# A transformer layer kernel on one Trainium2 core: new order of the projections and of the small work ahead of the attention

**Trace summary.** How to read it: one execution, slowest core, us unless ns; L and a number is a source line. 1 busy time by engine, 2 the same in 40 slices (tenths; PEclk the granted TensorE clock), 3 DMA queues, 4 the chain that set the end, 5 groups by cost and what they waited for, 6 DMA issues and landing times.

```text
span 1007.7 us, 14254 instructions
## 1 busy us (share of the span) xinstructions
PE 902.2 (90%) x5936; PEld 517.9 (51%) x5936; DVE 375.9 (37%) x985; ACT 213.2 (21%) x468; POOL 0.5 (0%) x5
## 2 busy tenths in 40 slices
PE   2599868997999999999959995889889999999994
PEld 0388634554555544555327883445455553555531
DVE  0376283634422232222233818364351232212323
ACT  1331325413111101111031133342221101111012
POOL 0000000000000000000000000000000000000000
PEclk9899978999999999999969998799979999999998
DMA  9998538934299999999993656660419999999971
GB/s 337 390 369 254 188 147 303 386 147 167 112 375 386 428 388 385 384 392 423 367 369 105 200 180 231 227 275 0 167 41 375 419 396 385 384 388 427 385 307 64
DMA packets 63102, 293.54 MB, mean 291 GB/s; under 512 B 2484, under 2 KB 12852, under 8 KB 50744
## 3 DMA queue, kind: packets, MB, share of 16 engines
q1 hardware_dynamic: 62880, 292.01, 73.4%
q10 hardware_dynamic: 152, 0.54, 0.2%
HBM read 291.49 MB, written 1.05 MB: 290 GB/s over the span
## 4 chain that ended last, share of the span: by engine, by line
PE 83%; DVE 8%; ACT 3%; DMA 2%; issue 2%; SPq 1%; DVEq 0%; ACTq 0%
PE bank L562 22%; PE bank L531 12%; PE bank L371 11%; PE bank L584 11%; PE bank L775 6%; PE bank L417 4%; PE bank L599 3%; DMA ring<-ada_w_in 2%; PE bank L518 2%; PE bank L381 2%; PE bank L492 1%; PE bank L720 1%; PE bank L507 1%; PE bank L446 1%; PE bank L573 1%
## 5 line engine op out<-in xcount | busy, mean ns | idle before, releaser
L562 PE MATMUL bank<-ring,arena 128*32 128x512 f32 x2048 | 226.0, 593 | 0.0
L562 PEld LDWEIGHTS bank<-ring,arena 128*32 128x32 f32 x2048 | 64.6, 110 | 143.0 <-issue 142.5
L531 PEld LDWEIGHTS bank<-sel,xn 128*128 128x128 f32 x512 | 124.2, 334 | 12.0 <-issue 11.7
L531 PE MATMUL bank<-sel,xn 128*128 128x128 f32 x512 | 128.3, 407 | 0.1
L371 PE MATMUL bank<-hT,ring 128*128 128x256 f32 x512 | 114.3, 385 | 2.7 <-ACT hT L897 2.7
L584 PE MATMUL bank<-ring,hidT 128*32 128x512 f32 x1024 | 113.2, 594 | 1.6 <-ACT hidT L925 1.6
L371 PEld LDWEIGHTS bank<-hT,ring 128*128 128x128 f32 x512 | 98.0, 193 | 20.0 <-issue 3.4
L1259 DVE SCALAR_TENSOR_TENSOR raw<-bank,wslot,grow 128x512 f32<-128x512 f32 x32 | 22.6, 748 | 156.6 <-PE bank L584 156.6
L417 PE MATMUL bank<-ring,scz 128*32 128x512 f32 x384 | 53.5, 685 | 22.6 <-DMA ring<-ada_w_in 22.6
L584 PEld LDWEIGHTS bank<-ring,hidT 128*32 128x32 f32 x1024 | 32.5, 110 | 69.8 <-issue 68.1
L1275 DVE TENSOR_TENSOR x<-bank,x 128x512 f32<-128x512 f32 x64 | 40.1, 684 | 66.6 <-PE bank L599 66.4
(11 more groups left out here) (237 smaller groups left out, 783.5 us busy)
## 6 DMA issues: line engine op xcount, KB each, us to landing
ring<-moe_w_gate_in SPq DMA_DIRECT2D x32, 2048.0 KB, 11.5
ring<-moe_w_up_in SPq DMA_DIRECT2D x32, 2048.0 KB, 11.8
ring<-moe_w_down_in SPq DMA_DIRECT2D x32, 2048.0 KB, 9.4
ring<-ada_w_in SPq DMA_DIRECT2D x24, 2048.0 KB, 14.0
ring<-w_in_in SPq DMA_DIRECT2D x8, 2048.0 KB, 17.9
ring<-w_out_in SPq DMA_DIRECT2D x4, 2048.0 KB, 13.7
ring<-cmp_k_w_in SPq DMA_DIRECT2D x2, 2048.0 KB, 14.5
ring<-cmp_v_w_in SPq DMA_DIRECT2D x2, 2048.0 KB, 8.5
```

The source lines that it names most:

```text
L531: last = mm(b[:, (k % 4) * P:(k % 4 + 1) * P], xn[:, t, k:D:KD], sel[:, t, :], start=(t == 0), stop=(t == TT - 1))
L562: last = mm(b[o:o + QUAD, :], xg[:, k, o:o + QUAD], w[j][:, k * CH:(k + 1) * CH], start=(k == 0), stop=(k == KD - 1))
```

**Old kernel.**

| what | value |
|---|---|
| time, median of 3 runs | 1009.12 us (1008.03 to 1010.51) |
| profiled execution, its own time | 1009.63 us |
| its span in the trace | 1007.7 us |
| PE busy | 902.2 us (90%) |
| DVE busy | 375.9 us (37%) |
| ACT busy | 213.2 us (21%) |
| granted PE clock, mean | 0.944 of full speed |
| chain of waits, share by engine | PE 83%, DVE 8%, ACT 3%, DMA 2%, issue 2% |
| layer 0: first projection starts / first score product | 47.13 us / 158.46 us |
| layer 1: first projection starts / first score product | 529.49 us / 642.95 us |

**Task.**

```python
mod = silu(c) @ ada_w[l] + ada_b[l]                  # 6 parts of 1024
h = rmsnorm(x, norm1_g[l]) * (1 + sc1) + sh1
p = h @ w_in[l]
xl, gl, qa, kc, vc, ksl, vsl, kwn, vwn, gate_lg, cv = split(p)
# recurrence: 4-tap conv, two gates, scan, gelu gate
xc = causal_dwconv(xl, lru_conv_w, lru_conv_b)
r, i = sigmoid(xc @ wa + ba), sigmoid(xc @ wx + bx)  # block diagonal
a = exp(8 * r * log_sigmoid(lam)); u = sqrt(1 - a*a) * i * xc
h_t = a_t * h_(t-1) + u_t;  y_lru = h * gelu(gl)
# attention: rotary q, kc, ks, kw; compressed keys from windows of 32 tokens
kcmp = gelu(blocks(rope(kc)) @ w1k) @ w2k;  vcmp = gelu(blocks(vc) @ w1v) @ w2v
y_att = g0 * att(q, kcmp, vcmp) + g1 * att(q, ks, vs) + g2 * att(q, kw, vw)
# convolution: 31 taps, layernorm, silu
v = cv[:256] * sigmoid(cv[256:]);  y_cnv = silu(layernorm(causal_dwconv(v)))
y = concat(rmsnorm(y_lru), rmsnorm(y_att), rmsnorm(y_cnv)) * out_norm_g
x = x + g1 * (y @ w_out[l]);  x = x + g2 * moe(rmsnorm(x) * (1 + sc2) + sh2)
```

**Patch.** PE projects the convolution, q, k and v, window and, last, the recurrence. The four rotations stand between the k, v and window projections, the sums and the block and key copies between the two halves of the recurrence's projection, modulation pieces among the compression. DVE does the rotations straight after the 31 taps, then the convolution's mean, the recurrence's 4 taps, the blocks, and only then the recurrence's gates and scan; the last norm of the convolution (`conv_rows`) moves into the attention of the first 128 tokens. The loads follow the order of use. `crs2` and `hidp` lie elsewhere in SBUF. The diff is cut: of the DVE part the removed blocks that come back further down are left out.

```diff
@@ -173,7 +173,7 @@
         "out_ready", "stored", "pool_steps")
 
 
-OWN = ("conv", "ada4", "lru", "ada5", "q", "kv", "win", "ada6", "ada7", "cmpk", "cmpv", "ada8", "ada9", "ada10",
+OWN = ("conv", "ada4", "q", "ada5", "kv", "win", "lru", "cmpk", "cmpv", "ada6", "ada7", "ada8", "ada9", "ada10",
        "ada11")
 
 
@@ -292,12 +292,12 @@
                             for i in range(4))
         tv = yT[:, 2:4, :]
         cu, cth, csq = (arena[:, 512 * i:512 * (i + 1)].rearrange("p (a b) -> p a b", a=2) for i in range(3))
-        crs, crs2 = arena[:, 1536:1792], arena[:, 1792:2048]
+        crs, crs2 = arena[:, 1536:1792], yT[:, 4, :]
         vcT = arena[:, 2048:2304]
         glg = arena[:, 2304:2816].rearrange("p (a b) -> p a b", a=2)
         lrs = arena[:, 2816:3072]
         posi = grow[:, 0:S].bitcast(i32)
-        hidp = arena[:, 2304:2304 + CMP_HID]
+        hidp = arena[:, 0:CMP_HID]
         lgp = arena[:, 2048:2048 + S]
         ropa, ropb = arena[:, 0:512], arena[:, 512:1024]
 
@@ -644,26 +644,57 @@
             mod_cols(0, 1)
             for l in range(L):
                 rows_to_hT(l, 0)
+                def rope(lo, hi):
+
+                    wait_drained(*{0: ("q", l, 0), 2: ("q", l, 1), 4: ("kcks", l), 6: ("kw", l)}[lo])
+                    b = dve_job("rope", l, lo)
+                    mm(b[:, 0:(hi - lo) * S], C("rot"), raw[:, lo:hi, :], start=True, stop=True)\
+                        .then_inc(q["dve_full"], 1)
+
                 arrived(l, "conv")
                 for h in range(2):
                     last = proj_ch(act_job("conv", l, h), l, "conv", h * D_CONV, 2).then_inc(q["act_full"], 1)
                 used["head", l, "conv"] = written["conv", l, 1]
                 modulation(l, 2, 0, l, "ada4")
-                arrived(l, "lru")
-                for h in range(2):
-                    last = proj_ch(act_job("lru", l, h), l, "lru", h * D_LRU, 2).then_inc(q["act_full"], 1)
-                used["head", l, "lru"] = written["lru", l, 1]
-                modulation(l, 2, 1, l, "ada5")
                 arrived(l, "q")
                 for h in range(2):
                     last = proj_ch(act_job("q", l, h), l, "q", h * 2 * P, 2).then_inc(q["act_full"], 1)
                 used["head", l, "q"] = written["q", l, 1]
+                modulation(l, 2, 1, l, "ada5")
                 arrived(l, "kv")
                 b = act_job("kcks", l)
                 proj_ch(b, l, "kv", 0, 1)
                 proj_ch(b, l, "kv", 2 * P, 1, at=S).then_inc(q["act_full"], 1)
                 proj_ch(act_job("vc", l), l, "kv", P, 1).then_inc(q["act_full"], 1)
-
+                rope(0, 2)
+                rope(2, 4)
+                arrived(l, "win")
+                proj_ch(act_job("kw", l), l, "win", 0, 1).then_inc(q["act_full"], 1)
+                rope(4, 6)
+                proj_tok(act_job("vs", l), l, "kv", 3 * P, P).then_inc(q["act_full"], 1)
+                used["head", l, "kv"] = written["vs", l]
+                rope(6, 7)
+                proj_tok(act_job("vwin", l), l, "win", P, P + 3 * NH).then_inc(q["act_full"], 1)
+                used["head", l, "win"] = written["vwin", l]
+                b = dve_job("conv_mean", l)
+                pe.wait_ge(q["conv_sum"], n("conv_sum"))
+                sum_rows(b, cacc, "dve_full")
+                arrived(l, "lru")
+                proj_ch(act_job("lru", l, 0), l, "lru", 0, 2).then_inc(q["act_full"], 1)
+                dup = C("dup").rearrange("p (a b) -> p a b", a=2)
+                pe.wait_ge(q["rope_ready"], n("rope_ready"))
+                for h in range(NKV):
+                    b = dve_job("blk", l, h)
+                    mm(b[:, 0:S], dup[:, h, :], raw[:, 4, :], start=True, stop=True)
+                    mm(b[:, S:2 * S], dup[:, h, :], vcT, start=True, stop=True).then_inc(q["dve_full"], 1)
+                for h in range(NKV):
+                    b = act_job("kcat", l, h)
+                    mm(b[:, :], dup[:, h, :], raw[:, 5:7, :], start=True, stop=True).then_inc(q["act_full"], 1)
+                proj_ch(act_job("lru", l, 1), l, "lru", D_LRU, 2).then_inc(q["act_full"], 1)
+                used["head", l, "lru"] = written["lru", l, 1]
+                b = act_job("conv_sd", l)
+                pe.wait_ge(q["conv_sq"], n("conv_sq"))
+                sum_rows(b, csq, "act_full")
                 pe.wait_ge(q["lru_conv"], n("lru_conv"))
                 for name in ("wa", "wx"):
                     b = act_job(name, l)
@@ -671,45 +702,7 @@
                     for ct in range(2):
                         last = mm(b[:, ct * S:(ct + 1) * S], w[:, ct, :], xc[:, ct, :], start=True, stop=True)
                     last.then_inc(q["act_full"], 1)
-                b = dve_job("conv_mean", l)
-                pe.wait_ge(q["conv_sum"], n("conv_sum"))
-                sum_rows(b, cacc, "dve_full")
-                proj_tok(act_job("vs", l), l, "kv", 3 * P, P).then_inc(q["act_full"], 1)
-                used["head", l, "kv"] = written["vs", l]
-                arrived(l, "win")
-                proj_ch(act_job("kw", l), l, "win", 0, 1).then_inc(q["act_full"], 1)
-                proj_tok(act_job("vwin", l), l, "win", P, P + 3 * NH).then_inc(q["act_full"], 1)
-                used["head", l, "win"] = written["vwin", l]
                 modulation(l, 3, 0, l, "ada6")
-                modulation(l, 3, 1, l, "ada7")
-
-                wait_drained("kw", l)
-                for lo, hi in ((0, 2), (2, 4), (4, 6), (6, 7)):
-                    b = dve_job("rope", l, lo)
-                    mm(b[:, 0:(hi - lo) * S], C("rot"), raw[:, lo:hi, :], start=True, stop=True)\
-                        .then_inc(q["dve_full"], 1)
-                b = act_job("conv_sd", l)
-                pe.wait_ge(q["conv_sq"], n("conv_sq"))
-                sum_rows(b, csq, "act_full")
-                b = act_job("lru_rms", l)
-                pe.wait_ge(q["lru_sq"], n("lru_sq"))
-                sum_rows(b, thr, "act_full")
-                mod_row(2, l)
-
-                pe.wait_ge(q["rope_ready"], n("rope_ready"))
-                dup = C("dup").rearrange("p (a b) -> p a b", a=2)
-                for h in range(NKV):
-                    b = act_job("kcat", l, h)
-                    mm(b[:, :], dup[:, h, :], raw[:, 5:7, :], start=True, stop=True).then_inc(q["act_full"], 1)
-                for h in range(NKV):
-                    b = dve_job("blk", l, h)
-                    mm(b[:, 0:S], dup[:, h, :], raw[:, 4, :], start=True, stop=True)
-                    mm(b[:, S:2 * S], dup[:, h, :], vcT, start=True, stop=True).then_inc(q["dve_full"], 1)
-                mod_cols(l, 3)
-                b = act_job("conv_rms", l)
-                pe.wait_ge(q["conv_sq2"], n("conv_sq2"))
-                sum_rows(b, csq, "act_full")
-
                 wait_drained("blk", l, 1)
                 b = act_job("cmp", l)
                 for name in CMP:
@@ -722,6 +715,7 @@
                 last.then_inc(q["act_full"], 1)
                 for name in CMP:
                     used["head", l, name] = written["cmp", l]
+                modulation(l, 3, 1, l, "ada7")
                 wait_drained("cmp", l)
                 for kv in range(2):
                     b = act_job("hidc", l, kv)
@@ -729,6 +723,7 @@
                         last = mm(b[:, m_ * 32:(m_ + 1) * 32], hidp[64 * kv:64 * kv + 64, m_ * P:(m_ + 1) * P],
                                   C("fold")[64 * kv:64 * kv + 64, :], start=True, stop=True)
                     last.then_inc(q["act_full"], 1)
+                mod_row(2, l)
                 wait_drained("hidc", l, 1)
                 b = act_job("kcmp", l)
                 w2 = W(l, "w2k").rearrange("p (a b) -> p a b", a=2)
@@ -743,12 +738,19 @@
                         last = mm(b[0:NCMP, h * HD:(h + 1) * HD], hidc[:, 1, m_, 16 * h:16 * h + NCMP],
                                   w2[:, m_, :], start=(m_ == 0), stop=(m_ == 1))
                 last.then_inc(q["dve_full"], 1)
+                mod_cols(l, 3)
+                b = act_job("lru_rms", l)
+                pe.wait_ge(q["lru_sq"], n("lru_sq"))
+                sum_rows(b, thr, "act_full")
                 b = dve_job("vblk", l)
                 wait_drained("vcmp", l)
                 rep = C("rep", NCMP).rearrange("p (a b) -> p a b", a=2)
                 for h in range(NKV):
                     last = mm(b[0:NH * NCMP, 0:HD], rep[:, h, :], vcmp[:, h, :], start=(h == 0), stop=(h == NKV - 1))
                 last.then_inc(q["dve_full"], 1)
+                b = act_job("conv_rms", l)
+                pe.wait_ge(q["conv_sq2"], n("conv_sq2"))
+                sum_rows(b, csq, "act_full")
                 wait_drained("kcmp", l)
                 wait_drained("kcat", l, 1)
                 wait_drained("vblk", l)
@@ -973,14 +975,21 @@
                 b = full()
                 A(cth, b[:, :], ACT.Tanh, scale=0.5).then_inc(q["act_free"], 1)
                 modulation(l, 2, 0)
-                evac(xlp[:, :, LRU_W - 1:])
```

(170 more changed lines are left out.)

**Estimate beforehand.** PE bounds the kernel except one stretch per layer, where it waits for DVE. Per layer, 14.0 us less 4.5 of remaining waits, plus 4 to 5 of clock, gives 14 us; 28 us for both, so 981 us, range 974 to 992.

**Outcome.** Change in run time: -3.7%.

The changed kernel takes 971.23 us (median of 4 runs, 969.55 to 973.5) against 1008.72 us for the kernel before (median of 4 runs, one more than above). The ratio is 0.9627, with a 95% interval of 0.9600 to 0.9654: 37 us are gone. The profiled execution has a span of 971.7 us, where the one before had 1007.7 us. It is the slowest of the four (973.5 us), so the spans differ by 36.0 us and the medians by 37.5. PE's mean clock went from 0.944 to 0.954, PE's busy time from 902.2 to 889.2 us, with the same 5936 product instructions; DVE and ACT do as much work as before.

The account below looks back on a forecast made before the run.

Parts of the forecast that it names:

- What bounds the stretch: Between the last projection and first score product of each layer, PE waits 14.03 of 38.00 us for late DVE.
- The waits that would remain: Per layer, PE still waits 3 to 4 us behind ACT's table loads and 1 us for DVE at the attention's start.
- The clock: Shorter gaps keep PE's clock up; a modulation piece (3.20 against 1.92 us) and neighbours give 3 to 5 us per layer.
- The sum and the range: 14 us per layer, 28 us for both layers; 981 us predicted, range 974 to 992 us.
- The strongest way to the other side: Ring's last modulation pieces arrive late in an earlier attention and ACT's list behind the gates holds PE; together 1014 us.
- What takes the waits away: Rotations and blocks in DVE's first idle time, under about 18 us of projections, and modulation pieces during the compression remove most waits.

**Why the prediction was wrong: the gain was 37 us, not 28.**

The main cause of the measured gain: ahead of the attention PE no longer waits for DVE's and ACT's tail, 22.0 us less idle time in the two layers. Beside that the same products took 13.1 us less busy time at a higher granted clock. Together that is 35.1 of the 36.0 us between the two traces. That such waits cost clock was shown by filling those of the old kernel with 17 products per layer that compute nothing: it ran in 994.06 us instead of 1008.41, with no order changed. Of the 13.1 us, 3.3 lie at a place where the clock's drop does not follow from these waits, so some 10 us are left for them.

- **What bounds the stretch: right.** The forecast held that PE bounds the kernel but for one stretch per layer, where it waits 14.0 us for DVE. In layer 0 of the old kernel the trace has eight waits there, 14.5 us, of which 1.5 are two waits on ACT. The four largest, 11.4 us, are all on DVE, for a bank that the first rotation still held (4.44), the last rotation (1.15), a bank that the blocks held (3.46) and the convolution's square (2.34). Layer 1 has the same eight, in a stretch of 38 us and not 37. One reading was short: the forecast put DVE's 11.46 us of idle time before the scan down to a table load on ACT. That load took 1.28 us; ahead of it ACT's list had the emptying of the second modulation piece's bank, at 120.66 us, for which it had waited on PE.
- **The waits that would remain: mis-sized.** The forecast left 4.5 us per layer: 3 to 4 behind ACT's list of tables and 1 at the start of the attention. Measured were 1.4 us and 1.3 us in layer 0, 2.7 together, and 1.4 and 1.6 in layer 1. ACT's list did have five table loads of 1.28 us ahead of the silu, between 122.04 and 136.85, as reckoned, but the square behind the silu was ready only 0.64 us after PE had run out of other products, since the second modulation piece, the gate row, the modulation columns and the recurrence's sum stood in between. With pieces, row and columns put back ahead of the compression the waits for ACT among the small products and for the convolution's square were 0.50, 1.01 and 1.41 us instead of 0.24, 0.33 and 0.64, and the kernel took 977.91 us, some 6 us more. The whole idle time of the stretch fell by 11.7 and 10.3 us, where the forecast had 9.5.
- **The clock: mis-sized, and read from the wrong product.** The forecast had 4 to 5 us per layer in its sum (3 to 5 where it argues for them), from one modulation piece at half clock, 3.20 us against 1.92, and its neighbours. PE's busy time fell by 6.9 and 6.2 us. But that piece gained nothing, it took 3.64 us in the new kernel. The time came back elsewhere: the compression's 64 products took 5.42 us in the old kernel and 3.66 in the new one (1.8 us), the three sums over channels 5.05 and 3.16 us (1.9), and a group of score products with the mask's product behind it, in the second half of the attention, 3.90 and 2.25 us (1.65). The last of these cannot be put down to the waits. The modulation pieces between took 1.92 us, so the clock had long been back; and with the waits gone but the recurrence projected second this group took 3.90 us again in both layers, while in a kernel where PE still waited 5.2 us for the convolution's square it took 2.25 in layer 0 (3.89 in layer 1). Without it the busy time fell by 5.2 and 4.6 us per layer, near the forecast, though not in the product that it had named, which is luck.
- **The sum and the range.** 28 us were forecast for both layers, 37 measured. The waits missed by 3 us (19 against 22.0) and the clock by 4 us (9 against 13.1), of which 3.3 are that group in the second half of the attention. A further 0.9 us lie outside the two stretches and 1.5 between the traces and the medians. All went the same way. The range ended at 974 us.
- **The strongest way to the other side did not come about.** The forecast's time for it, 1014 us, does not follow from its terms either: if the 14 us of each layer are eaten up, 1009 us are left. The last modulation weights, released only by the compression, were not late: no product of the attention waited for a transfer, although the profile has the DMA engines fully busy from 139.9 to 161.6 us (a share of 1.05). ACT's list behind the late gates held PE itself for 0.24 and 0.33 us.
- **What takes the waits away: right as far as it was tested, but not separated.** The forecast gave them to rotations and blocks in DVE's first idle time and to modulation pieces among the compression. The rotations do start there, at 90.1 us; the blocks come later, at 116.0, but still ahead of the scan. With the rotations alone moved the kernel took 1002.63 us, 6 us less. With key copies and blocks moved up on PE as well it took 997.12 us, 12 us less; on DVE the blocks still stood behind the scan, and PE waited 2.2 us for a bank that they held and 5.2 us for the convolution's square, whose sum stood ahead of the compression. With the recurrence projected second as of old but all else in the new order it took 973.65 us. So projecting the recurrence last, the first thing that the change does, is worth some 3 us, which the intervals do not tell from nothing. The last two kernels are 22 us apart. The modulation pieces among the compression were measured by themselves, 6 us. How the other 15 us divide between the blocks ahead of the scan on DVE, the compression ahead of both last norm sums, the root's place on ACT and the convolution's last norm was not run and stays open; with the blocks behind the scan, the sums' place alone could have let the compression start at most 6.3 us sooner in layer 0 (at 137.95 instead of 144.24).

The table loads that make ACT's tail so long last as long as the Trainium skill (ScalarE: Activation LUTs, "What ACT_TABLE_LOAD costs") says, about 1283 ns for each load; the trace agrees, with 1.28 us at every one. The section adds a drain of about 1380 ns for each switch of tables. The trace shows none: around the load at 122.04 us the next activation started 1.31 us after the one before it had ended.

**What to carry to other kernels.**

Where the engine that bounds a kernel waits for another one's tail, list what each of its next jobs truly needs, and put the jobs with ready inputs ahead of those that need the tail (here the blocks ahead of the scan, and the compression ahead of the norm sums, two moves that were not measured apart); then put the independent pieces between the small dependent products. Price the clock with the wait: look at every product between and after the waits until one takes its full-speed time again, and add those differences to the sum as an estimate (here 1.8 us in the compression and 1.9 us in the sums, in each layer). A drop that comes after products at full speed need not belong to the wait. To find out what the clock is worth before anything is reordered, fill the waits with products that compute nothing, each fill no longer than its wait.

**What the runs showed of the hardware.**

- Work that computes nothing made the old kernel faster by 14 us (1008.41 to 994.06), as it kept the granted clock at 1.00 over a stretch where it had been 0.82. Even fills that ran some 10 us per layer over their waits left the time unchanged, 1007.17 against 1009.12 us (0.9971 to 1.0003).
- The clock can be low behind short waits. In the changed kernel PE was busy for 18.01 of the 19.40 us before the attention at a clock of 1.00, then came waits of 0.64 and 1.32 us, and the clock over the next 21.6 us was 0.84, with one modulation piece of 3.64 us instead of 1.92. The Trainium skill (TensorE: Matmul & The Clock Gate, "Why this matters for your kernels") advises against longer idle gaps between bursts of products; the filled waits above, of up to 4.44 us, agree.
- It can also fall where PE hardly waits. In the old kernel with fitted fills PE was busy for 11.20 of the 11.24 us before 175.17 us of the trace, at a clock of 0.96, and for all of the next 5.21 us, at 0.75; a group of score products took 2.08 us there instead of 1.13. What made the clock fall in either case was not isolated.
- A product of 128x128 by 128x512 in f32 occupies PE for 0.86 us at full clock, as two entries of 0.59 us that overlap; back to back, ten entries took 4.46 us. Reading the 0.59 us, or the count of entries, as the product's price gives a wrong one.
